# One over root in the Rwkv outputs' norm: an exponential of a logarithm on ScalarE in place of a root on ScalarE and a reciprocal on VectorE

### Which function is being tuned?

```python
GN_EPS = 64e-5
def standardize_heads(y, eps):
    yf = y.astype(jnp.float32)
    mu = jnp.mean(yf, -1, keepdims=True)
    var = jnp.mean(jnp.square(yf - mu), -1, keepdims=True)
    return (yf - mu) * lax.rsqrt(var + eps)
...
    yr = rwkv7_scan(rr, w, kr, vr, kk, a)
    yr = (standardize_heads(yr, GN_EPS) * r_gn_g.astype(f32).reshape(R_HEADS, R_HDIM)
          + r_gn_b.astype(f32).reshape(R_HEADS, R_HDIM))
    yr = yr + jnp.sum(rr * kr * r_rk.astype(f32), -1, keepdims=True) * vr
    y_r = (yr.reshape(B, S, R_WIDTH) * g.astype(f32)).astype(h.dtype)
    return jnp.concatenate([y_m, y_r], -1) @ w_out
```

### What does the change do?

The root and the reciprocal become a natural logarithm and an exponential with a scale of -0.5, both on ACT and in place; a wait by ACT on its own semaphore stands between the two. DVE's reciprocal goes. The program has no explicit load of ACT's function tables before or after; the compiler places them.

```diff
         @block.scalar
         def _(act):
+            chain = Chain(act, G("act_step"))
             act.wait_ge(*G("head_ready").ge(0))
...
             for p in range(PAIRS):
                 fill.act(act, 4)
                 act.wait_ge(*G("sums_ready").ge(PAIRS + p + 1))
-                nc.scalar.activation(square[p], k.banks[p], ACT.Sqrt, bias=k.vec("gn_eps"), scale=1.0 / RHD).then_inc(*G("root_ready").inc())
+                chain(nc.scalar.activation(square[p], k.banks[p], ACT.Ln, bias=k.vec("gn_eps"), scale=1.0 / RHD))
+                nc.scalar.activation(square[p], square[p], ACT.Exp, scale=-0.5).then_inc(*G("root_ready").inc())
             fill.end_act(act)
...
             for p in range(PAIRS):
                 dve.wait_ge(*G("root_ready").ge(p + 1))
-                chain(nc.vector.reciprocal(square[p], square[p]))
                 chain(nc.vector.scalar_tensor_tensor(out=y[p], in0=y[p], scalar=k.vec("r_gn_g", p), in1=square[p],
                                                      op0=ALU.mult, op1=ALU.mult))
```

### Where does the old version spend its time?

How to read it: one execution, slowest core, us unless ns; L and a number is a source line. 1 busy time by engine, 2 the same in 40 slices (tenths; PEclk the granted TensorE clock), 3 DMA queues, 4 the chain that set the end, 5 groups by cost and what they waited for, 6 DMA issues and landing times. The chain is left out here.

```text
span 1659.5 us, 25012 instructions
## 1 busy us (share of the span) xinstructions
PE 1604.1 (97%) x10298; PEld 1240.0 (75%) x10298; DVE 911.4 (55%) x1464; ACT 690.1 (42%) x1184; POOL 704.6 (42%) x353
## 2 busy tenths in 40 slices
PE   6999999899999899999999999999999999999999
PEld 5876667788887688888888888476676567787787
DVE  5957888546842337555541157697537663324251
ACT  4544454324433442222233234434645465455441
POOL 4533335134642145555564445443134412463342
PEclk9999999999999999999999999999999999999999
DMA  5321111002432032323323334022112220442132
GB/s 184 136 78 62 51 55 50 4 30 94 161 105 74 26 102 76 102 90 101 102 93 105 97 131 124 17 64 64 46 56 71 89 64 26 139 156 86 51 100 78
DMA packets 39713, 138.54 MB, mean 83 GB/s; under 512 B 4400, under 2 KB 5680, under 8 KB 38320
## 3 DMA queue, kind: packets, MB, share of 16 engines
q1 hardware_dynamic: 39600, 136.94, 26.0%
HBM read 132.73 MB, written 4.19 MB: 83 GB/s over the span
## 5 line engine op out<-in xcount | busy, mean ns | idle before, releaser
L396 POOL TENSOR_TENSOR parts<-ring,parts 128x1024 fp32r<-128x1024 f32 (+3 forms) x250 | 579.1, 2322 | 807.4 <-ACT parts L387 807.2
L435 PE MATMUL banks<-h_hi,parts 128*128 128x512 f32 x1120 | 460.2, 411 | 3.4 <-PEq L295 3.4
L437 PE MATMUL banks<-h_hi,parts 128*128 128x512 f32 x1120 | 437.5, 391 | 0.0
L436 PE MATMUL banks<-h_lo,parts 128*128 128x512 f32 x1120 | 437.1, 390 | 0.0
L387 ACT CAST parts<-ring 128x1024 fp32r<-128x1024 f32 (+3 forms) x251 | 244.8, 979 | 134.9 <-PE banks L437 134.7
L435 PEld LDWEIGHTS banks<-h_hi,parts 128*128 128x128 f32 x1120 | 210.9, 188 | 61.8 <-issue 18.1
L436 PEld LDWEIGHTS banks<-h_lo,parts 128*128 128x128 f32 x1120 | 211.0, 188 | 45.1 <-issue 4.5
L437 PEld LDWEIGHTS banks<-h_hi,parts 128*128 128x128 f32 x1120 | 210.6, 188 | 44.9
L3116 ACT CAST ffn_act_hi<-ffn_gate 128x512 fp32r<-128x512 f32 x22 | 13.7, 622 | 162.8 <-DVE ffn_gate L3015 162.8
L437 PE MATMUL banks<-ffn_act_hi,parts 128*128 128x512 f32 x176 | 68.5, 389 | 0.0
L436 PE MATMUL banks<-ffn_act_lo,parts 128*128 128x512 f32 x176 | 68.5, 389 | 0.0
(11 more groups left out here) (607 smaller groups left out, 2963.1 us busy)
## 6 DMA issues: line engine op xcount, KB each, us to landing
ring<-weights SPq DMA_DIRECT2D x211, 512.0 KB, 3.5
ring<-weights SPq DMA_DIRECT2D x24, 256.0 KB, 2.6
x<-xT SPq DMA_DIRECT2D x4, 1024.0 KB, 6.1
ring<-weights SPq DMA_DIRECT2D x8, 384.0 KB, 3.0
x_spill<-x SPq DMA_DIRECT2D x2, 1024.0 KB, 4.8
x<-x_spill SPq DMA_DIRECT2D x1, 2048.0 KB, 9.1
outT<-x SPq DMA_DIRECT2D x8, 256.0 KB, 2.0
ring<-weights SPq DMA_DIRECT2D x8, 192.0 KB, 2.4
```

Of the source, the lines that this page charges most:

```text
L396: self.nc.gpsimd.tensor_tensor(self.parts[:, t % PARTS, 1, 0:w], self.ring[:, t % SLOTS, 0:w], self.parts[:, t % PARTS, 0, 0:w].bitcast(F3 ...
L435: nc.tensor.matmul(out, w.hi, x.hi, start=first, stop=False)
L436: nc.tensor.matmul(out, w.hi, x.lo, start=False, stop=False)
L437: return nc.tensor.matmul(out, w.lo, x.hi, start=False, stop=last)
```

### How fast was the old version?

| what | before |
|---|---|
| device time, median of 3 runs | 1663.01 us (1658.45 to 1665.16) |
| the profiled execution's own time | 1661.35 us |
| its span in the trace | 1659.5 us |
| PE busy | 1604.1 us (97%) |
| DVE busy | 911.4 us (55%) |
| ACT busy | 690.1 us (42%) |
| POOL busy | 704.6 us (42%) |
| granted clock of PE, mean | 0.996 |
| root of the norm, L2455 ACT, four times | 0.69 us each, starts 408.6 to 417.4 us |
| reciprocal of the norm, L2483 DVE, four times | 3.34 us each, starts 409.3 to 431.5 us |

### What was predicted before the run?

The prediction took PE to bound the kernel around the change; ACT's table loads would lengthen PE's wait from 0.7 to 7.5 us, so 1663.0 + 6.8 = 1669.8 us. It forecast 1669.5 us, 8 times in 10 between 1665 and 1674.

### Faster or slower?

Slower: a run takes 0.52% more time than it did.

The changed kernel takes 1670.73 us (median of 7 runs, 1667.33 to 1673.26) against 1663.06 us for the kernel before (7 runs). The ratio is 1.0052, 95% interval 1.0038 to 1.0066: 8.6 us more, with 6.3 to 11.0 us as the bounds. The change makes the kernel a little slower. The profiled execution of after took 1668.96 us, its span is 1667.1 us.

A forecast was written before the change was run, and what follows sets the result against it.

The forecast's parts named there:

- the sum: Whole kernel: a wait of PE growing from 0.7 to 7.5 us adds 6.8 us to 1663.0, giving 1669.8 us.
- Ln and Exp would evict each other: On ACT, where the root took 0.69 us: two table loads per pair, each pair holding ACT about 3.9 us.
- The rival: On ACT: one table serves both functions, about 0.7 us more per pair, time near 1664 us; no separate chance given.
- The sum on ACT: Ahead of the copy out of bank 7: three pairs, five loads, one copy, one cast; copy begins near 420.6, not 413.76 us.
- ACT's second activations themselves matter little: On ACT, without loads between: about 0.7 us more per pair, copy out of bank 7 only about 1 us later.
- the freed DVE time ends no wait: From 395 to 455 us: four reciprocals of 3.35 us each go from DVE, but PE does not wait for DVE there.
- bank 7 is the way: PE's first value step waits for ACT's last key copy out of bank 7, starting near 421.0 instead of 414.17 us.
- the fourth pair delays only casts with slack: On ACT: the fourth Ln and Exp delay only casts of tiles made three ahead; no size given.
- The 6.8 us stay: After PE's longer wait for bank 7: the 6.8 us are kept to the end, 1663.0 + 6.8 = 1669.8 us.
- PE is busy throughout what follows: After the wait at PE's first value step: PE stays busy, so the 6.8 us are not made up.

### Why was the prediction right, and the term that it lacked?

The main cause: in the changed kernel each logarithm and each exponential of the four pairs brings a table load of 1.28 us on ACT, eight in all, six of them ahead of ACT's copy of the last keys out of bank 7. PE needs that bank for its next product, and waits 7.53 us where it waited 0.69 us. With the exponentials gathered behind the last logarithm, the same activations with two loads, the kernel took 1663.02 us, a ratio of 1.0008 (0.9992 to 1.0024) to the kernel before, against 1.0052 (1.0038 to 1.0066) for the change. With a root and a square in the two places, two activations per pair and no load, it took 1664.85 us, a ratio of 1.0013 (0.9995 to 1.0031).

Below, the stage is the stretch from the start of the norm's last square to ACT's first copy of values. It took 19.26 us before the change and 28.39 us after.

- The forecast of 1669.5 us, 1665 to 1674, held: 1670.73 us. That gives a slowdown of 0.46% by the medians and 0.52% by the ratio, on the line between the two outcomes that were given 0.68 (within 0.5%) and 0.30 (slower by more). That the time came so near is in part luck: the sum missed 2.29 us at this place, told below, and the times, 6.3 to 11.0 us apart by their interval, can't tell its 6.8 us from the 9.13 us by which the stage grew.
- That Ln and Exp would evict each other, two loads per pair, was right: eight loads stand in the trace. The evidence was a single pair elsewhere in the kernel before, whose Ln and next Exp each had a load of 1.28 us. The rival, one table for both at about 1664 us, did not come. The Trainium skill's page "ScalarE: Activation LUTs", section "Table sets: the hidden batching unit", counts one load for a logarithm followed by an exponential, since one set holds both; the trace disagrees and decides. Why the compiler placed the loads so, no run here shows.
- The sum on ACT, of the loads, activations, copy and cast ahead of the last key copy, was right to 0.15 us: the copy was forecast at 420.6 us and came at 420.73, PE's next step at 421.0 and came at 421.14, the wait at 7.5 and came at 7.53 us. Two small errors in it nearly cancel: an exponential took 0.63 us and not 0.69, and the overlaps came to 0.14 us where the sum allowed some 0.3.
- That ACT's second activations themselves matter little was right: with a root and a square in the same places, without loads, the stage grew by 0.65 us, near the 1 us that the prediction gave for the activations without loads between them.
- That the freed DVE time ends no wait was right. In the changed kernel DVE is done with the norm early and then waits 14.3 us for ACT's high parts of the norm's output. With the root and the square, where the reciprocals are gone too, the stage was 0.65 us longer, not shorter.
- That bank 7 is the way was right: with the first value product moved to banks 4 and 5 and all loads kept, the wait for the copy vanished, and the delay of the stage fell from 9.1 to 2.9 us, which came by late weight tiles and the clock. That the fourth pair delays only casts with slack was right too: from 395 to 460 us PE of the changed kernel waits for nothing but that copy.
- What the sum lacked is the clock. "The 6.8 us stay" took the longer wait, 7.5 us in place of 0.7, for the whole price. In the wait PE's granted clock fell (0.65 from 413.6 to 421.1 us) and stayed low in the work behind it (0.57 to 427 us), which made that work 2.29 us longer. With 32 spare matmuls in the wait the clock stayed at 1.00 and the stage was 6.85 us longer than before the change, not 9.13. The measured cost at this place is 6.84 + 2.29 = 9.13 us.
- "PE is busy throughout what follows" held as far as it matters: a thousand microseconds on, a copy of the second block still comes 9.20 us later (1403.66 against 1394.46). The profiled spans differ by only 7.6 us, because the execution before met a lower clock (0.94) near 1450 us that the one after did not.

### What carries over to other kernels?

Before replacing one function of ACT by two, look in the trace for a place where the two already follow each other, and count the loads there; then either gather each function's calls behind one load, or see that no copy which frees a bank stands behind them in ACT's program. An engine that is 42% busy can still hold up a 97% busy one: what counts is which of its instructions the busy one waits for next. And a wait on PE can cost more than its length, as the work behind it may run at the lower clock: the wait of 7.53 us cost 2.29 us more behind it, while behind those of 0.9 and 1.35 us, in the two runs with fewer loads, the clock stayed at 1.00.

### What did the runs show of the hardware?

- A switch of ACT's table costs 1.3 us here: the logarithm of 409.11 us ends at 409.80 and the exponential that reads its result starts at 411.11, 1.31 us later, with the load of 1.28 us between. The Trainium skill's page "ScalarE: Activation LUTs", section "What ACT_TABLE_LOAD costs", gives the same 1283 ns for the load and some 1380 ns of drain beside it; these traces leave no room for that drain.
- The load of a next function runs before that function's input is there: the load ahead of the fourth logarithm ran at 422.05 us, and the logarithm then waited for PE for another 3.36 us, until 426.69 us, so that load cost nothing.
- PE's clock falls in places that differ from one execution to the next of nearly the same program. Behind the same wait of 2.10 us near 1450 us it fell in the execution before the change (0.94 over 30 us) and not in the one after (1.00). The last square of the norm, with the same instructions ahead of it, began between 404.3 us (values in banks 4 and 5; mean clock 1.00 up to 400 us) and 413.8 us (root and square; 0.98). So spans of single executions can't settle a difference of a few microseconds; the length of the stage in which the change lies, read with its clock, could here.
